# A transformer layer on eight cores: 2 KB weight rows, down-projection products placed inside up-projection tiles, and no second copy of x

### What does this kernel compute?

```python
h = rms_norm(x, g_mix)
q_a,k_a,v_a, q_m,k_m,v_m,o_m, i_m,f_m, g_a,g_m = split(h @ w_in)      # widths 3*512, 4*512, 4+4, 2*1024
A = causal_attention(rope(q_a), rope(k_a), v_a) @ w_branch_attn       # 8 heads of 64
M = (head_norm(mlstm(silu(conv4(q_m)), silu(conv4(k_m)), v_m, i_m, f_m)) * sigmoid(o_m)) @ w_branch_mlstm
x = x + (sigmoid(g_a) * A + sigmoid(g_m) * M) @ w_out
gate, up = split(conv3(rms_norm(x, g_ffn) @ w_up))                     # 2 * 2816
x = x + (silu(gate) * up) @ w_down
out = rms_norm(x, g_final)
```

### What was edited?

Weights are stored with rows of 512 numbers (2 KB) in place of 2048 (8 KB). Down-projection items, and the product that adds the residual (RES), are held back and issued inside a tile of the up projection, when `left()` has come down to ROOM (twice that for RES). Tiles of OUT and UP with nothing held use 128 weight columns instead of 64 when `left()` is at most COVER. x by tokens is not loaded; the sums of squares come from the transposed x, squared by ScalarE, added by GpSimd, and summed over partitions by TensorE (item "ss"). Several gate and mLSTM items stand at other places, and four banks take turns in place of three from the first score on.

```diff
-BEGUN, REFILL, COVER = 14, 195, 88
+BEGUN, REFILL, COVER, ROOM = 14, 195, 40, 20
...
-    at = {3: [("gates_if",)], 8: [("rstd",)], 10: [("gates",)], 11: [("QM",)], 13: [("GM", 0, 0), ("GM", 0, 1)],
-          15: [("O",)], 16: [("gcol",), ("decay",), ("expm",)], 17: [("GM", 1, 0), ("GM", 1, 1)], 18: [("cos",), ("sin",)],
-          20: [("mscore", 0), ("mscore", 1)], 21: [("mscore", 2), ("mscore", 3)], 22: [("GA", 0, 0), ("GA", 0, 1)],
-          23: [("num", 0)], 24: [("QA",), ("num", 1)], 25: [("score", 0), ("score", 1)],
-          26: [("hmT",), ("GA", 1, 0), ("GA", 1, 1)], 27: [("score", 2), ("score", 3)], 28: [("probT", 0), ("probT", 1)],
+    at = {3: [("gates_if",)], 6: [("ss",)], 8: [("rstd",)], 10: [("gates",)], 11: [("GM", 0, 0), ("GM", 0, 1)], 13: [("O",)],
+          15: [("QM",)], 16: [("GM", 1, 0), ("GM", 1, 1)], 17: [("gcol",), ("decay",), ("expm",)], 18: [("cos",), ("sin",)],
+          20: [("mscore", 0), ("mscore", 1)], 21: [("mscore", 2), ("mscore", 3)], 22: [("GA", 0, 0), ("GA", 0, 1), ("num", 0)],
+          23: [("QA",), ("num", 1)], 25: [("score", 0), ("score", 1)], 26: [("GA", 1, 0), ("GA", 1, 1)],
+          27: [("score", 2), ("score", 3)], 28: [("hmT",), ("probT", 0), ("probT", 1)],
...
-ORDER += [("probT", 6), ("probT", 7)] + [("pv", _h) for _h in range(AH)] + [("atT",),
-          ("BA", 0), ("BA", 1), ("OUT", 0, 0), ("OUT", 1, 0), ("OUT", 0, 1), ("OUT", 1, 1),
-          ("UP", 0, 0), ("UP", 1, 0), ("ss2",), ("UP", 0, 1), ("UP", 1, 1)]
-for _u in range(2, NU):
-    ORDER += [("UP", _u, 0), ("UP", _u, 1), ("DN", _u - 2)]
-ORDER += [("DN", NU - 2), ("DN", NU - 1)]
+HELD = {('UP', 0, 0): ('RES',), ('UP', 2, 0): ('DN', 0), ('UP', 3, 0): ('DN', 1), ('UP', 4, 0): ('DN', 2), ('UP', 5, 0): ('DN', 3), ('UP', 6, 0): ('DN', 4), ('UP', 7, 0): ('DN', 5), ('UP', 8, 0): ('DN', 6), ('UP', 9, 0): ('DN', 7), ('UP', 10, 0): ('DN', 8)}
+
+ORDER += [("probT", 6), ("probT", 7)] + [("pv", _h) for _h in range(AH)] + [("atT",), ("BA", 0), ("BA", 1), ("OUT", 0, 0),
+          ("OUT", 1, 0), ("OUT", 0, 1), ("OUT", 1, 1), ("UP", 0, 0), ("ss2",), ("UP", 0, 1)]
+ORDER += [("UP", _u, _h) for _u in range(1, NU) for _h in range(2)]
+for _tile, _item in HELD.items():
+    ORDER.insert(ORDER.index(_tile), _item)
+ORDER += [("DN", _c) for _c in range(NU) if ("DN", _c) not in HELD.values()]
...
-UPPER_AT = {9: 3, 12: 4, 16: 5, 20: 6, 24: 7}
-LOWER_AT = {10: 3, 13: 4, 17: 5, 21: 6, 25: 7}
+UPPER_AT = {9: 3, 11: 4, 16: 5, 20: 6, 24: 7}
+LOWER_AT = {10: 3, 11: 4, 17: 5, 21: 6, 26: 7}
...
-            while 4 + turn % 3 in under_way.values():
+            asked |= name == "score"
+            banks = 4 if asked else 3
+            while 4 + turn % banks in under_way.values():
...
-                sp.dma_start(raw(n), w[n]).then_inc(w_loaded[slot_of[n]], 16)
+                sp.dma_start(blocks_of(raw(n)), w[n].rearrange("k p c -> p k c")).then_inc(w_loaded[slot_of[n]], 16)
...
-            for t in range(NT):
-                sp.dma_start(xt[:, t, :], x_tok[:, t, :]).then_inc(xt_loaded[t], 16)
...
+            for k in range(1, KT):
+                pool.wait_ge(sq_ready, k + 1)
+                ins = pool.tensor_tensor(sq[:, 0, :], sq[:, 0, :], sq[:, k, :], ALU.add)
+                if k < KT - 1:
+                    link(ins)
+            ins.then_inc(sums_ready, 1)
...
-            act.wait_ge(eps_ready, 1)
+            for k in range(KT):
+                act.activation(sq[:, k, :], x_win[:, k, :], ACT.Square).then_inc(sq_ready, 1)
             split_hi(2)
-            for t in range(NT):
-                act.wait_ge(xt_loaded[t], 16)
-                ins = act.activation(xt[:, t, :], xt[:, t, :], ACT.Square, accum_out=ss[:, t:t + 1])
-            link(ins)
-            act.activation(root[:, :], ss[:, :], ACT.Sqrt, scale=1.0 / D, bias=eps[:, :]).then_inc(root_ready, 1)
...
                 for t in range(4):
-                    tile = W_TILE
                     for k in range(KC):
+
+                        if held and pe.left() <= (ROOM if held[0][0] == "DN" else 2 * ROOM):
+                            long_products(held.pop())
+                        tile = W_TILE if alone or held or pe.left() > COVER else P
                         for at in range(0, P, tile):
...
+                if name == "ss":
+
+                    wait_bank(pe, tag)
+                    pe.wait_ge(sums_ready, 1)
+                    for t in range(NT):
+                        for at in range(0, P, W_TILE):
+                            c = t * P + at
+                            ins = pe.matmul(B(tag)[at:at + W_TILE, t:t + 1], sq[:, 0, c:c + W_TILE], ones_m[:, :],
+                                            start=t == 0, stop=t == NT - 1)
+                    ins.then_inc(fullsem(tag), 1)
...
+                if name in ("RES", "DN"):
+                    if item in HELD.values():
+                        held.append(item)
+                    else:
+                        long_products(item)
```

More of the change, by code:

```diff
@@ L149, in glu_late @@
 def glu_late(item):
-    if item[0] == "UP" and item[2]:
+    if item[0] == "UP" and not item[2]:
         return item[1]
-    if item == ("DN", NU - 3):
+    if item == ("DN", NU - 2):
         return NU
@@ L186, in plan_banks @@
     under_way = {}
-    attended = False
+    asked = attended = False
     done = False
@@ L206, in plan_banks @@
             use(item, 7)
+        elif name == "RES":
+            use(("DN",), 6)
         elif name == "DN":
-            if item[1] == 0:
-                use(("DN",), 6)
+            pass
         elif name == "SUM":
@@ L218, in plan_banks @@
         else:
-            while 4 + turn % 3 in under_way.values():
+            asked |= name == "score"
+            banks = 4 if asked else 3
+            while 4 + turn % banks in under_way.values():
                 turn += 1
-            use(item[:2], 4 + turn % 3)
+            use(item[:2], 4 + turn % banks)
             if halves:
-                under_way[item[:2]] = 4 + turn % 3
+                under_way[item[:2]] = 4 + turn % banks
             turn += 1
@@ L258, in split_12bit, with build @@
     return out
-def build(nc, xT, x_tok, params, g_final, w_if, key_mask, valid, w, out):
+def build(nc, xT, params, g_final, w_if, key_mask, valid, w, out):
     plan = plan_banks()
@@ L297, in build @@
         at_a = region(2 * SLOT)
-        xt = place("xt", [P, NT, D], F32, at_a)
+        sq = place("sq", [P, KT, WIN], F32, at_a)
         rows = place("rows", [MH, 6, WIN], F32, at_a)
-        valid_s = place("valid_s", [MH, WIN], F32, at_a + 6 * WIN * 4)
         pen = place("pen", [MH, WIN], F32, at_a + 7 * WIN * 4)
@@ L354, in build @@
         hmT, aT, gF = small("hmT", [P, MH, NQ]), small("aT", [P, 4, NQ]), small("gF", [P, BW])
-        mask_b = small("mask_b", [NQ, WIN], BF16)
+        mask_b, valid_s = small("mask_b", [NQ, WIN], BF16), small("valid_s", [MH, WIN])
         ident = small("ident", [P, P])
@@ L368, in build @@
         seed_i = small("seed_i", [NQ, MH], I32)
-        ss, root, var, rstd, newt = (small(n, [P, NP_]) for n in ("ss", "root", "var", "rstd", "newt"))
+        root, var, rstd, newt = (small(n, [P, NP_]) for n in ("root", "var", "rstd", "newt"))
         cosQ, sinQ = small("cosQ", [P, NQ]), small("sinQ", [P, NQ])
@@ L433, in build @@
         w_loaded = [sem(f"w_loaded{s}") for s in range(len(slots))]
-        x_loaded = [sem(f"x_loaded{c}") for c in range(KC + 1)]
-        xt_loaded, gf_loaded = [sem(f"xt_loaded{t}") for t in range(NT)], sem("gf_loaded")
+        x_loaded = [sem(f"x_loaded{k}") for k in range(KT)]
+        sq_ready, sums_ready, gf_loaded = sem("sq_ready"), sem("sums_ready"), sem("gf_loaded")
         par_loaded, wif_loaded, mask_loaded, valid_loaded = (
@@ L519, in raw, with blocks_of @@
             return slots[slot_of[n]][:, :]
+        def blocks_of(tile):
+            return tile.rearrange("p (k c) -> p k c", k=KC)
         def hi(s):
@@ L541, in load @@
                     sp.wait_ge(hraw_ready, 1)
+                    sp.wait_ge(sq_ready, KT)
                     wait_full(sp, ("gates_if",))
@@ L556, in _ @@
                 part = slice(k * BW, (k + 1) * BW)
-                sp.dma_start(raw(0)[:, part], w[0][:, part]).then_inc(w0_loaded[k], 16)
-            sp.dma_start(x_win[:, KC:KT, :], xT[:, KC:KT, :]).then_inc(x_loaded[KC], 16)
+                sp.dma_start(raw(0)[:, part], w[0, k]).then_inc(w0_loaded[k], 16)
+            for k in range(KC, KT):
+                sp.dma_start(x_win[:, k, :], xT[:, k, :]).then_inc(x_loaded[k], 16)
             sp.dma_start(wif[:, :, :], w_if).then_inc(wif_loaded, 16)
@@ L566, in _ @@
                 if n == SPLITS[3] + 1:
-                    sp.wait_ge(root_ready, 1)
                     sp.dma_start(valid_s[:, :], valid).then_inc(valid_loaded, 16)
@@ L583, in _ @@
             link = steps.link
-            link(pool.memset(ss[:, :], 1.0))
             pool.memset(ones_r[:, :], 1.0)
@@ L592, in _ @@
             pool.wait_ge(par_loaded, 16)
```

(43 more changed lines are left out.)

### Where does the old version spend its time?

How to read it: one execution, slowest core, us unless ns; L and a number is a source line. 1 busy time by engine, 2 the same in 40 slices (tenths; PEclk the granted TensorE clock), 3 DMA queues, 4 the chain that set the end, 5 groups by cost and what they waited for, 6 DMA issues and landing times.

```text
span 305.3 us, 8673 instructions; the slowest of 8 cores (295.1 to 305.3 us)
## 1 busy us (share of the span) xinstructions
PE 246.9 (81%) x3579; PEld 204.3 (67%) x3579; DVE 133.1 (44%) x327; ACT 90.8 (30%) x199; POOL 4.6 (2%) x17
## 2 busy tenths in 40 slices
PE   4496999999497999997599896756876887799972
PEld 4373777888376888995397586755765665778820
DVE  0448663686888207653813332201043333245322
ACT  0625836404216146534013412000052011021131
POOL 1002020000000000000000000000000000000000
PEclk9999999999967999999769999798899999799977
DMA  5999998654707640783059999999999999960001
GB/s 72 244 335 293 337 323 310 250 235 141 277 9 268 242 173 0 257 312 126 0 181 336 348 315 317 313 357 330 346 342 336 338 343 321 354 277 5 4 0 34
DMA packets 11531, 71.76 MB, mean 235 GB/s; under 512 B 1311, under 2 KB 1567, under 8 KB 3429
## 3 DMA queue, kind: packets, MB, share of 16 engines
q1 hardware_dynamic: 11269, 70.93, 69.1%
q10 hardware_dynamic: 224, 0.28, 0.4%
HBM read 70.94 MB, written 0.26 MB: 233 GB/s over the span
## 4 chain that ended last, share of the span: by engine, by line
PE 47%; DVE 18%; issue 14%; ACT 7%; DMA 6%; SPq 5%; DVEq 1%; ACTq 0%
PE ps L240 46%; DMA xt<-x_tok 6%; DVE cacc L1002 2%; DVE w_lo L824 2%; SPq L555 2%; ACT w_hi L624 1%; SPq L551 1%; ACT ps L693 1%; DVE cacc L1000 1%; SPq L557 1%; DVE ps L997 1%; DVE kmT L1011 1%; PE ps L244 1%; DVE prob L1040 1%; DVE qcv L1071 1%
## 5 line engine op out<-in xcount | busy, mean ns | idle before, releaser
L240 PEld LDWEIGHTS ps<-h,w_slot 128*64 128x64 f32 x1408 | 47.8, 144 | 17.9 <-issue 17.4
L240 PE MATMUL ps<-h,w_slot 128*64 128x66 f32 x1408 | 48.6, 229 | 13.3 <-issue 13.3
L240 PE MATMUL ps<-h_own,w_slot 128*64 128x66 f32 (+1 forms) x896 | 31.8, 239 | 5.3 <-DVE nmax L1041 3.1
L240 PEld LDWEIGHTS ps<-h_own,w_slot 128*64 128x64 f32 x896 | 30.9, 153 | 7.6 <-issue 7.6
L240 PE MATMUL ps<-hT_hi,w_hi 128*128 128x512 f32 x64 | 27.6, 431 | 5.7 <-DVE w_lo L824 5.7
L240 PE MATMUL ps<-w_hi,hT_hi 128*128 128x512 f32 x64 | 26.0, 438 | 7.2 <-ACT w_hi L637 5.8
L786 ACT ACTIVATE cv<-ps,par 128x64 f32<-128x64 f32 x44 | 10.2, 317 | 54.3 <-DVE ps L1167 54.3
L240 PE MATMUL ps<-hT_lo,w_hi 128*128 128x512 f32 x64 | 26.1, 408 | 0.0
L240 PE MATMUL ps<-hT_hi,w_lo 128*128 128x512 f32 x64 | 25.9, 405 | 0.0
L240 PE MATMUL ps<-w_slot,glu 128*64 128x512 f32 x88 | 23.3, 636 | 2.3 <-DVE glu L1188 2.3
L1180 DVE SCALAR_TENSOR_TENSOR cv<-ps,par,cv 128x64 f32<-128x64 f32 x88 | 18.9, 277 | 14.1 <-ACT cv L786 12.9
(11 more groups left out here) (213 smaller groups left out, 286.3 us busy)
## 6 DMA issues: line engine op xcount, KB each, us to landing
w_slot<-w SPq DMA_DIRECT2D x62, 1024.0 KB, 14.0
xt<-x_tok SPq DMA_DIRECT2D x4, 512.0 KB, 17.9
x_win<-xT SPq DMA_DIRECT2D x4, 256.0 KB, 9.1
w_slot<-w SPq DMA_DIRECT2D x4, 256.0 KB, 9.6
x_win<-xT SPq DMA_DIRECT2D x1, 1024.0 KB, 12.7
gF<-g_final SPq DMA_DIRECT2D x2, 128.0 KB, 11.4
par<-params ACTq DMA_DIRECT2D x1, 145.5 KB, 7.4
mask_f<-key_mask SPq DMA_DIRECT2D x1, 132.0 KB
```

Source lines behind the costliest of these rows:

```text
L240: return self.eng.matmul(out, lhsT, rhs, start=start, stop=stop)
```

### What were the times without the change?

| | before |
|---|---|
| time, median of 2 runs | 306.26 us (304.25 to 308.28) |
| time of the profiled execution | 306.83 us |
| span of its slowest core (core 5) | 305.3 us |
| spans of the eight cores | 295.1 to 305.3 us |
| TensorE busy | 246.9 us (81%), 3579 matmul records |
| VectorE / ScalarE / GpSimd busy | 133.1 / 90.8 / 4.6 us |
| chain that ended last | PE 47%, DVE 18%, issue 14%, ACT 7%, DMA of x_tok 6% |
| DMA | 71.76 MB in 11531 packets, mean 235 GB/s |
| loads of weights | 62 of 1024 KB and 4 of 256 KB |

### What happened to the run time?

Faster: a run takes 2.0% less time than it did.

The changed kernel takes 299.08 us (median of 11 runs, 297.63 to 304.37) against 306.76 us for the kernel before on the same chip (10 runs). The ratio is 0.9803, 95% interval 0.9757 to 0.985: some 2% faster, with 2% itself inside the interval, and about half of the 4.2% that were forecast. Ratios are formed without the executions in which the cores of one die ran at a lower clock, so they are not the quotient of the medians.

The account below looks back on a forecast made before the run. It took TensorE's stops, then the DMA stream ending near 272 us, as the bound. 306.3 - 15 (stops) + 3 (wide tiles) - 1 (front) = 293.3 us; predicted 293.5 us, range 285 to 305.

Parts of the forecast that it names:

- 12 of its 13 us from the tail: Output, up and down projections from 197 us on: 15 us of stops go, wide tiles cost 3 us.
- The stops of TensorE lie on the path, and 15 of the 20 us will go: Output, up and down projections from 197 us on: ten stops, 20.0 us in all, of which 15 us would go.
- a second help: At TensorE's stops from 197 us on: shorter packets may shorten the instruction fetch too; no separate size given.
- The reading that TensorE waits for its next instructions: At the stops, mostly 1.4 to 2.9 us each: TensorE waits for instructions behind weight packets while the DMA is full.
- The products of 128 columns that cover the stops (wide tiles) cost 3 us: Near the stops: 128-column products take 125 ns a record, narrow ones 31 ns; expected cost 3 us.
- The DMA stream still ends near 272 us and TensorE can follow it: End of the weight stream, near 272 us: last blocks, gated unit and norm follow it, returning nothing more than 12 us.
- The rival that was named, costlier 2 KB rows: Weight stream, 160 to 272 us: 10% lower rate makes 112 us 124, kernel 309 us; slower by over 2% had chance 0.10.
- Not loading x by tokens gains 1 us at the front: Before 40 us: 2 MB less is worth about 6 us of DMA, TensorE idles only 3.2 us; 1 us gained.

Follow-up runs that it names:

- the new front alone: Kernel before with the new sums of squares, x by tokens not loaded, and new gate and mLSTM order; 8 KB rows, old tail: 305.0 us, ratio 0.9811.

### Why was the prediction right in its direction and wrong in its size?

The main cause of the measured gain is the new order of the gate and mLSTM items, with the turns of the banks that go with it. It lets the branch projection, the first item behind the attention, start at 181.0 us in place of 185.9 us (median core; 181.1 in place of 192.0 us on the slowest). From there to the last down projection, called the tail here, both kernels take the same time, 107.4 and 107.5 us. With the old order put back and all else of the change kept (8 KB rows) the start went to 194.6 us and the kernel to 310.59 us, against 296.13 us with the new order on the same chip. The new placing of products in the tail was needed to keep the early start: taken out of the changed kernel, it left a tail of 115.0 us and no gain (ratio 1.0056), though put alone into the kernel before it gained nothing either (ratio 1.0016).

The direction was right in part by luck: the forecast had 12 of its 13 us from the tail, which gave nothing, and the gain came from the order, to which the forecast gave nothing.

- *The stops of TensorE lie on the path, and 15 of the 20 us will go.* Right as to the stops: in the tail they fell from 20.5 to 3.2 us. It was the placing of long and wide products that did it: with 2 KB rows alone 17.0 us of stops were left, with the placing alone 6.4 us. The 2 KB rows, named as a second help, hardly were one. The reading that TensorE waits for its next instructions is borne out by the trace of the kernel before: a DMA queue marked as one for instructions brought 29 loads of 16 KB, and on the slowest core one of them began within 1 us of the beginning of each of the ten stops. Three more began in 280 to 290 us, with the weights loaded, and there TensorE did not stop.

```profile
q8 instruction: 29, 0.48, 0.6%
```

- *The products of 128 columns that cover the stops (wide tiles) cost 3 us.* This term of the sum failed by the most. The price of one record was right (125 ns against 31 ns forecast, 134 against 34 ns measured); their number was taken too low. There are 160, since wide tiles fill every way to a refill point that a held item doesn't fill, some 12 records for each pair of the up projection even where a down projection is held. They take 21.6 us where narrow ones would take 11.3 us, so the term is 10.3 us. The new tail on the kernel before therefore gained nothing (ratio 1.0016). It isn't simply waste: with the wide tiles taken out of the up projection alone, the stops in the tail were 14.2 us, and the kernel took 301.66 us against 296.13 us with them, same chip.

- *The DMA stream still ends near 272 us and TensorE can follow it.* Failed; the DMA was full until some 277 us (slowest core, full share to 260 us and 0.84 in 260 to 280 us). The rival that was named, costlier 2 KB rows, is at work beside the forecast mechanism: full stretches ran at 314.0 in place of 336.5 GB/s, 7% less, where the rival supposed 10%. The rival's 309 us do not follow from its own terms: 12 us more of stream on top of the forecast's sum make 305.3 us. As the stops were gone, TensorE caught up with the stream and waited 3.8 us for it (median core); on one chip the 2 KB rows cost 2.7 us (298.86 against 296.13 us), and the tail 2.8 us.

- *Not loading x by tokens gains 1 us at the front.* Wrong in sign, and it left out the order. The additions on GpSimd and the later root were to eat only a part of what the missing load gives; the new way to the sums of squares cost 8 us. Up to the twelfth of the 32 items for keys and values nothing differs but the sums of squares and the rows, and it began at 55.3 us in place of 47.1 (median cores), 8 us later, and no earlier with rows of 8 KB (55.5 to 56.1 us, another chip); the median core idled 12.1 us in the first 60 us, in place of 7.5, at a clock of 0.87 in 40 to 60 us in place of 1.00. The waits of TensorE in 28 to 60 us, slowest core of the changed kernel; the kernel before waits there 2.1 us for w_lo, the low part of the weights, and 1.8 us for the weights of the gates, and not for sq, which holds the sums of squares:

```profile
PE ps L246 <- DVE w_lo L834: 4.0, 1, 4.0
PE ps L246 <- POOL sq L607: 1.8, 1, 1.8
```

The order, which the forecast gave nothing, won back 13 us. Part of this is the hole at 140 to 160 us, in which TensorE had idled 3.5 us at a clock of 0.79 (medians) and now idles 0.0 us at 1.00. The stretch of the kernel before, core 5, showed it:

```profile
140.00:160.00 20.00, 14.25 (x159) 11.66 (x159) 10.31 (x30) 3.12 (x10) 0.00 (x0) 0.74 0.22 70
```

TensorE's waits of the kernel before in 136 to 160 us say for what:

```profile
PE ps L240 <- DVE nmax L1041: 3.1, 1, 3.1
PE ps L240 <- DVE qT_lo L973: 2.2, 1, 2.2
```

For the changed kernel the same stretch has no wait at all. In the old order the second half of gate A stood behind the mLSTM transpose, which needs a result of VectorE; in the new one it stands ahead of it, the attention queries (QA) come one step earlier, and four banks take turns from the first score on. Which of these fills how much was not told apart. The hole and its waits could be read in the trace before the run.

Put as one sum for the tail (medians): stops -17.4 us, busy TensorE +11.0 us, other waits +5.4 us (2.3 to 7.7), that is -1.0 us, and as medians do not add up exactly, the tail itself differs by 0.1 us. Of the other waits 3.8 us are for weights and go with 8 KB rows; among the rest are waits for the gated unit at the end (2.3 us in one piece before, 3.6 us after, core 5).

What stays open: the parts don't add up. The new tail gained nothing on the old front, but 9 us on the new one (305.0 us with the new front alone, 296.13 us with both, same chip). The new front alone had a clock of 0.805 in the tail, the kernel before 0.92 and the full change 0.94 to 0.97. An early start by itself need not lengthen the tail: two cores of the kernel before began the branch projection at 181.4 and 181.6 us and took 107.2 and 109.5 us, like the later ones. Nor is the clock of 0.81 all of it: with the new front alone two cores never had it and still took 111.7 and 114.0 us, with 20.8 to 21.7 us of stops. Whether the early start on all cores at once, the narrow tiles or the chip's state lowered the clock was not told apart. Nor was the new order run with the old sums of squares.

### What carries over to other kernels?

A cover for a stop is priced by what it adds: count every instruction that takes the dear form, not only the places where it is wanted, and set the sum against the stop. Where the DMA is full and TensorE about as long, taking idle time off TensorE only moves the limit to the stream, so the bytes per us of the stream must be watched in the same change. A new way to compute a small thing and a new order of the work belong in separate runs: here one cost 8 us and the other gave back 13, and the trace told them apart only by the start of items that both kernels have in common.

### What did the runs show of the hardware?

- 1 MB loads with rows of 2 KB ran at 315.0 GB/s, with rows of 8 KB at 334.5 GB/s (medians of eight cores in 205 to 265 us, all cores loading, same chip), while the DMA was full in both.
- With the DMA full, TensorE stood still for up to 3.7 us at a time (1.4 to 2.9 us on the slowest core) about every 125 matmul records, 20 us in the tail; with the queues empty it didn't. The Trainium skill (Runtime: NRT & Kernel Launch, "Instruction fetch mechanics") says that an engine's instructions are fetched in blocks of 256 by a DMA queue of its own, and calls the cost mostly hidden. The trace agrees as to the blocks and the queue, with 125 matmuls and as many weight loads between two stops and 29 loads of 16 KB on a queue of their own; that the cost is hidden does not hold here while the weights stream.
- With float32 and 66 columns moved, a record with 64 weight columns took a quarter of the time of one with 128 (34 against 134 ns), so the same work took half the time in the narrow form.
- In several runs stretches of 20 us had a mean granted clock of 0.81 on some cores, between the two levels of 1.2 and 2.4 GHz (with the new front alone 0.81 in 240 to 280 us on five cores), though TensorE was busy 17 to 19 of the 20 us. It came on pairs of cores: with no wide tiles in the up projection cores 2, 3, 6 and 7 had 0.81 in 260 to 280 us and cores 0, 1, 4 and 5 had 1.00. None of the profiled runs with wide tiles in the up projection and the new front showed it; the kernel before with the new tail did on two cores (0.81 in 220 to 240 us). That the tiles are the reason was not tested.
